# Splitting the decay products of a Mamba-2 scan into two fp32r parts, built on GpSimd alone

**Profiler page.** How to read it: one execution, slowest core, us unless ns; L and a number is a source line. 1 busy time by engine, 2 the same in 40 slices (tenths; PEclk the granted TensorE clock), 3 DMA queues, 4 the chain that set the end, 5 groups by cost and what they waited for, 6 DMA issues and landing times. The chain is left out here.

```text
span 1863.8 us, 22039 instructions
## 1 busy us (share of the span) xinstructions
PE 1530.9 (82%) x7021; PEld 1145.1 (61%) x7021; DVE 1044.7 (56%) x1514; ACT 759.7 (41%) x1247; POOL 425.4 (23%) x456
## 2 busy tenths in 40 slices
PE   6998975797979858968499999973985399999980
PEld 5796655686868657844376766641563376666750
DVE  4643972646454652135376676737435577767644
ACT  4335632545444462032355555521102255555530
POOL 2002351212112100020243433321000233444420
PEclk9998977999989978988799999985997599999995
DMA  5100002000000022083499999938114379999946
GB/s 185 47 1 1 1 1 67 12 24 12 23 11 12 1 79 103 1 314 147 173 353 354 358 354 358 357 137 345 73 27 191 120 301 357 365 359 360 351 192 275
DMA packets 87611, 316.87 MB, mean 170 GB/s; under 512 B 23105, under 2 KB 41195, under 8 KB 60408
## 3 DMA queue, kind: packets, MB, share of 16 engines
q1 hardware_dynamic: 67097, 274.04, 38.6%
q0 software_dynamic: 19296, 33.60, 4.8%
q10 hardware_dynamic: 1152, 8.39, 1.1%
HBM read 298.13 MB, written 54.53 MB: 189 GB/s over the span
## 5 line engine op out<-in xcount | busy, mean ns | idle before, releaser
L88 DVE TENSOR_TENSOR w_lo_e<-w_raw,w_hi_e 128x2048 fp32r<-128x2048 f32 x128 | 292.5, 2294 | 131.7 <-ACT w_hi_e L1630 131.6
L1630 ACT ACTIVATE w_hi_e<-w_raw 128x2048 fp32r<-128x2048 f32 x128 | 244.2, 1917 | 83.1 <-DMA w_raw<-in_expert_w 56.6
L1593 PE MATMUL ps<-w,hiddenT_e 128*128 128x512 f32 x512 | 234.5, 601 | 9.7 <-DVE hiddenT_e L1678 9.7
L1612 PE MATMUL ps<-w_hi_e,xT_hi_e 128*128 128x512 f32 x512 | 206.7, 404 | 0.0
L1612 PE MATMUL ps<-w_hi_e,xT_lo_e 128*128 128x512 f32 x512 | 201.2, 393 | 0.0
L1612 PE MATMUL ps<-w_lo_e,xT_hi_e 128*128 128x512 f32 x512 | 200.8, 392 | 0.0
L1593 PEld LDWEIGHTS ps<-w,hiddenT_e 128*128 128x128 f32 x512 | 98.4, 193 | 109.3 <-issue 104.5
L1540 POOL DMA_INDIRECT y_rows<-y_block_e,scatter_rows_e x64 | 65.0, 1016 | 352.2 <-DVE y_block_e L1683 318.0
L88 DVE TENSOR_TENSOR xT_lo_e<-ps,xT_hi_e 128x512 fp32r<-128x512 f32 x132 | 85.1, 686 | 79.4 <-ACT xT_hi_e L1636 79.3
L1641 ACT ACTIVATE y_block_e<-ps 128x512 f32<-128x512 f32 x64 | 38.2, 597 | 195.0 <-PE ps L1593 195.0
L894 PE MATMUL ps<-w_qkv_hi,hT_mix_hi 128*128 128x384 f32 x256 | 89.8, 351 | 26.9 <-DVE w_qkv_lo L88 25.4
(11 more groups left out here) (321 smaller groups left out, 3009.5 us busy)
## 6 DMA issues: line engine op xcount, KB each, us to landing
w_raw<-in_expert_w SPq DMA_DIRECT2D x128, 1024.0 KB, 14.0
w<-in_expert_w SPq DMA_DIRECT2D x64, 1024.0 KB, 9.0
h_rows<-h_ffn SPq DMA_DIRECT2D x16, 512.0 KB, 15.1
y_by_token_mix<-y_rows SPq DMA_DIRECT2D x8, 1024.0 KB, 12.5
w_fourier_dft<-fourier_rows SPq DMA_DIRECT2D x4, 2048.0 KB, 23.8
y_by_token<-y_rows ACTq DMA_DIRECT2D x8, 1024.0 KB, 11.2
w_ssd_raw<-in_w_in SPq DMA_DIRECT2D x5, 1024.0 KB, 5.7
w_qkv_raw<-in_w_in SPq DMA_DIRECT2D x9, 512.0 KB, 4.0
```

The source lines that it names most:

```text
L88: return e.tensor_tensor(out=out, in0=a, in1=b, op=op)
L1593: last = nc.tensor.matmul(g.ps[:, 5 + half, :], hT[:, j, :], w2s[:, s, j, half * HALF:(half + 1) * HALF], start=j == 0, stop=j == 1)
L1612: last = nc.tensor.matmul(g.ps[:, s, :], a[:, s, j, :], b[:, s, :, j, :], start=j == 0 and n == 0, stop=j == KT - 1 and n == 2)
L1630: nc.scalar.activation(wh[:, s, n, :, :], raw[:, s, n, :, :], ACT.Copy).then_inc(whr, 1)
```

**Old kernel.**

| what | value |
|---|---|
| median of 3 executions | 1865.65 us (1864.08 to 1867.89) |
| the profiled execution, its own time | 1865.65 us |
| its span in the profile | 1863.8 us |
| busy: PE / DVE / ACT / POOL | 1530.9 / 1044.7 / 759.7 / 425.4 us |

**Reference program.**

```python
def segsum(a):
    t = a.shape[-1]
    rep = jnp.broadcast_to(a[..., :, None], a.shape + (t,))
    strict = jnp.tril(jnp.ones((t, t), dtype=bool), -1)
    rep = jnp.where(strict, rep, 0.0)
    ss = jnp.cumsum(rep, axis=-2)
    return jnp.where(jnp.tril(jnp.ones((t, t), dtype=bool)), ss, -jnp.inf)
...
    l_mat = jnp.exp(segsum(ac))
    y_diag = jnp.einsum('bclhn,bcshn,bhcls,bcshp->bclhp', cc, bc, l_mat, xc)
...
    y_f = ssd_scan(xs * dt_f[..., None], dt_f * a[0], bh, ch)
    flip = lambda t: jnp.flip(t, axis=1)
    y_b = flip(ssd_scan(flip(xs * dt_b[..., None]), flip(dt_b * a[1]), flip(bh), flip(ch)))
```

**Change tried.**

`dta` is split by VectorE into a part rounded to fp32r (`a_hi`, copied into `ahl[:, 0]`) and the remainder (`ahl[:, 1]`). `a_masked` is now fp32r and its first index is the part, no longer the buffer, so that it has one buffer. GpSimd writes all of it, in four instructions for each chunk (two parts, two directions); ScalarE's share is gone. Each `segsums` now has 8 fp32r matmuls where it had 4 fp32 ones. The two triangles that they multiply with are copied to fp32r once.

```diff
--- before.py
+++ after.py
@@ -569,7 +569,10 @@
         r1, r2 = sb("dt_pos", [P, NC, 16]), sb("dt_abs", [P, NC, 16])
         ex = sb("decays", [P, 384])
         half_mask = lambda gr: g.masks[:, 5 * P + gr:5 * P + gr + 1]
-        am = sb("a_masked", [P, 2, 2, SSD_H, P])
+        am = ctx.enter_context(nc.sbuf_tensor("a_masked", [P, 2, 2, SSD_H, P], F32R))
+        ahl = sb("dta_parts", [P, 2, NC, 16])
+        a_hi = ctx.enter_context(nc.sbuf_tensor("dta_hi", [P, NC, 16], F32R))
+        masks_r = ctx.enter_context(nc.sbuf_tensor("masks_r", [P, 2, P], F32R))
         lm = sb("l_mat", [P, 2, 2, SSD_H, P])
         cb = sb("cb_masked", [P, 2, 2, P])
         xd = sb("x_dt", [P, 2, SSD_W])
@@ -581,8 +584,8 @@
         ss, rs = sb("ssd_sumsq", [P, NC]), sb("ssd_rstd", [P, NC])
         dtm = [g.sem(f"softplus_{n}") for n in ("in", "exp", "ln")]
         ar, cum, exr, wdr = g.sem("dta_ready"), g.sem("cumsums_ready"), g.sem("decays_ready"), g.sem("state_weights_ready")
-        vs = g.sem("dve_ssd_step")
-        amf, amb, seg, lr, mr = g.sem("a_masked_forward_ready"), g.sem("a_masked_backward_ready"), g.sem("segsum_ready"), g.sem("l_exp_ready"), g.sem("m_ready")
+        vs, apr, mkr = g.sem("dve_ssd_step"), g.sem("dta_parts_ready"), g.sem("masks_r_ready")
+        amr, seg, lr, mr = g.sem("a_masked_ready"), g.sem("segsum_ready"), g.sem("l_exp_ready"), g.sem("m_ready")
         cbr, yd, ydr = g.sem("cb_ready"), g.sem("y_diag_ready"), g.sem("y_diag_added")
         xdr, xwr, inc, inr = g.sem("x_dt_ready"), g.sem("x_decayed_ready"), g.sem("state_inc_ready"), g.sem("state_updated")
         yo, yor, cbu = g.sem("y_off_ready"), g.sem("y_off_added"), g.sem("cb_read")
@@ -600,7 +603,6 @@
                 nc.scalar.activation(r2[:], r2[:], ACT.Exp, scale=-1.0).then_inc(dtm[1], 1)
                 act.wait_ge(dtm[1], 1)
                 nc.scalar.activation(r2[:], r2[:], ACT.Ln, bias=1.0).then_inc(dtm[2], 1)
-                act.wait_ge(ar, 1)
                 act.wait_ge(cum, 1)
                 nc.scalar.activation(ex[:], g.ps[:, 7, 0:384], ACT.Exp).then_inc(exr, 1)
                 e4 = ex[:, 0:256].rearrange("p (q c h) -> p q c h", q=4, h=SSD_H)
@@ -615,22 +617,11 @@
                             last = nc.scalar.activation(xw[:, d, cols], xs[:, c, cols], ACT.Copy, scale=e4[:, 2 + d, c, h:h + 1])
                         last.then_inc(xwr, 1)
 
-                def masked(i):
-
-                    wait(act, seg, i - 1)
-                    for h in range(SSD_H):
-                        last = nc.scalar.activation(am[:, i % 2, 0, h, :], mask(M_LE), ACT.Copy, scale=a[:, i, h:h + 1])
-                    last.then_inc(amf, 1)
-
-                masked(0)
-                masked(1)
                 act.wait_ge(wdr, 2)
                 decayed(0)
                 for i in range(NC):
                     if 0 < i < NC - 1:
                         decayed(i)
-                    if 0 < i < NC - 1:
-                        masked(i + 1)
                     act.wait_ge(seg, i + 1)
                     wait(act, yd, i - 1)
                     nc.scalar.activation(lm[:, i % 2, 0].rearrange("p h n -> p (h n)"), g.ps[:, 0:2, :].rearrange("p a n -> p (a n)"),
@@ -652,13 +643,12 @@
                 nc.tensor.matmul(g.ps[:, 7, 256:384], mask(M_ONE), a[:].rearrange("p c n -> p (c n)"), start=True, stop=True).then_inc(cum, 1)
 
                 def segsums(i):
-                    pe.wait_ge(amf, i + 1)
-                    pe.wait_ge(amb, i + 1)
+                    pe.wait_ge(amr, 4 * i + 4)
                     wait(pe, lr, i)
                     for half in range(2):
-                        for d in range(2):
-                            last = nc.tensor.matmul(g.ps[:, half, :], mask((M_GT, M_LT)[d]),
-                                                    am[:, i % 2, d].rearrange("p h n -> p (h n)")[:, half * HALF:(half + 1) * HALF], start=d == 0, stop=d == 1)
+                        for n, (d, part) in enumerate(((0, 0), (0, 1), (1, 0), (1, 1))):
+                            last = nc.tensor.matmul(g.ps[:, half, :], masks_r[:, d, :],
+                                                    am[:, part, d].rearrange("p h n -> p (h n)")[:, half * HALF:(half + 1) * HALF], start=n == 0, stop=n == 3)
                     last.then_inc(seg, 1)
 
                 def cb_products(i):
@@ -671,6 +661,7 @@
                             pe.wait_ge(cbr, 2 * i + 1)
 
                 cb_products(0)
+                pe.wait_ge(mkr, 1)
                 segsums(0)
                 for i in range(NC):
                     if i + 1 < NC:
@@ -702,12 +693,14 @@
 
             @block.gpsimd
             def _(pool):
-                pool.wait_ge(ar, 1)
+                pool.wait_ge(apr, 2)
 
                 def masked(i):
-                    wait(pool, seg, i - 1)
-                    tt(nc.gpsimd, am[:, i % 2, 1], mask(M_GE).unsqueeze(1).to_broadcast([P, SSD_H, P]),
-                       a[:, i, 8:16].unsqueeze(2).to_broadcast([P, SSD_H, P]), ALU.mult).then_inc(amb, 1)
+                    wait(pool, seg, i)
+                    for part in range(2):
+                        for d in range(2):
+                            tt(nc.gpsimd, am[:, part, d], mask((M_LE, M_GE)[d]).unsqueeze(1).to_broadcast([P, SSD_H, P]),
+                               ahl[:, part, i, 8 * d:8 * d + 8].unsqueeze(2).to_broadcast([P, SSD_H, P]), ALU.mult).then_inc(amr, 1)
 
                 def gated(n):
 
@@ -749,6 +742,13 @@
                 tt(V, a[:], dt[:], b3(g.dtb[:, 16:32]), ALU.mult).then_inc(ar, 1)
 
                 dve.wait_ge(ar, 1)
+                step(V.tensor_copy(a_hi[:], a[:]))
+                V.tensor_copy(ahl[:, 0], a_hi[:].bitcast(F32)).then_inc(apr, 1)
+                tt(V, ahl[:, 1], a[:], a_hi[:].bitcast(F32), ALU.subtract).then_inc(apr, 1)
+                for d in range(2):
+                    ins = V.tensor_copy(masks_r[:, d, :], mask((M_GT, M_LT)[d]))
+                ins.then_inc(mkr, 1)
+
                 def start_sum(c):
                     return tt(V, hv(y[:, c, :]), hv(xs[:, c, 0:SSD_W]), bh(g.dskip[:]), ALU.mult)
```

**Outcome.** New time over old: 1.0089, so slower.

The changed kernel takes 1881.72 us (median of 4, 1880.10 to 1886.36) where the kernel before takes 1865.80 us (median of 4): 15.9 us more, ratio 1.0089 with a 95% interval of 1.0067 to 1.0110. The execution that was profiled took 1890.62 us, 8.9 us above that median, so its trace shows a larger loss (span 1888.8 against 1863.8 us) than the timed executions have on average.

What follows compares the result with a forecast made beforehand. The prediction took VectorE, slowed by GpSimd's masking, and the one-buffer loop to bound the scan: 9 us at the start plus 17 us over six chunks, less some 2 us, 24 us slower, 1889.5 us, range 1875 to 1903.

Steps and rivals of the forecast that it cites:

- Step 1: TensorE's segment sums: 8 fp32r matmuls of about 393 ns replace 8 records of 592 ns, 4.7 us become 3.1 per chunk.
- Step 2: One a_masked buffer: GpSimd's masking and the segment sum form a loop of at least 12.9 us; head start lost, about 9 us.
- Step 3: VectorE's SBUF products beside busier GpSimd: about 3 us more per chunk, nearly 16 us instead of 12.7, about 17 us for six.
- The share of six tenths: Of GpSimd's 7 us longer busy time per chunk, about six tenths was taken to fall over VectorE's SBUF products.
- spare time in the stage: Some 2 us taken off the scan stage's forecast loss for spare time elsewhere in it.
- The sum: Scan stage: 9 us at the start plus 17 us for six chunks, 26 us, less some 2 us: 24 us slower.
- The other side: Scan: GpSimd's products overlap VectorE's without cost, TensorE alone sets the pace, about 1860 us; chance of faster 0.05.

**Why the prediction was right in direction and cause, and too large in size.**

The prediction was slower by 24 us, 1889.5 us in a range of 1875 to 1903 us. Measured were 1881.72 us, 15.9 us slower: inside the range, the right way, its size about half again too large.

**The main cause** is that GpSimd's extra products hold up VectorE's. With three idle products per chunk added to the kernel before, that nobody waits for, it became 16.6 us slower, as much as the whole change cost (15.9 us). With the changed kernel's masking left out for chunks 2 to 7 and all its matmuls kept, it took 1859.09 us, 5.3 us less than the kernel before on the same chip, and VectorE's busy time in the stage fell from 127.0 to 99.3 us. In the traces, chunk 1 to chunk 7 grew by 15.7 us, of which 14.9 us are VectorE's busy time. TensorE's lower granted clock adds something at least once (one chunk of 17.33 us, TensorE busy for 17.27 us at 0.53, VectorE for 15.20 us); how much in all was not measured.

The page "SBUF — State Buffer" of the Trainium skill says in its section "Who interferes with whom" that a VectorE instruction with two SBUF inputs contends with a GpSimd instruction that reads SBUF. The trace agrees: the products with both inputs in SBUF went from a median of 692 to 1278 ns (`y` plus `y_off`) and from 1120 to 1479 ns (`l_mat`), and those that read one input from PSUM stayed at 691 ns. The same section says of VectorE's two-port modes that the later instruction fully blocks; for the two-input products here, the four of `l_mat` beside four of GpSimd's, 8.34 us against 8.80 us, look like the same taking of turns.

**Step 1, TensorE saves 1.6 us per chunk.** The size was right where TensorE set the pace: with the masking of chunks 2 to 7 left out in both kernels, every chunk took 11.54 us with fp32, and three of six took 9.93 or 9.94 us with fp32r. The sum of record times, 4.7 and 3.1 us, is too high for both, as records overlap: eight last 3.60 us with fp32 and 2.11 to 2.41 us with fp32r. It was right not to enter the saving in the sum. Even in that pair the fp32r kernel gained only 4.0 us over six chunks, and its longer start and tail (6.2 and 5.6 us) took more than that. With the masking, nothing of it was left: TensorE's busy time in the stage was 105.6 us against 103.0 us, as its granted clock fell from 0.84 to 0.72. Filling the saved time with matmuls by zeros brought the clock to 0.78 and left the kernel 23.3 us behind the kernel before, no better.

**Step 2, masking and segment sum wait for each other: 9 us at the start, and a loop of at least 12.9 us.** The start was sized too high: chunk 1's segment sum came 6.1 us later. The first segment sum began 2.5 us later in the stage (forecast 4 us) and the second lost another 3.5 us (forecast 5 us), as the four products took 8.4 and 8.8 us there, not 9.4 us, and the shorter segment sum between them came back sooner. The loop's length was wrong: three of the six chunks took 11.46 us or less (10.89 to 11.46 us), under the floor of 12.9 us, as four products took 8.8 us and the segment sum 2.1 to 2.4 us. In these short chunks the loop was the last wait, but for 0.8 us at most; TensorE's waits for masking came to 10.5 us in all, 9.0 us of them at the first two segment sums. On the whole the loop did not set the pace: a chunk took 15.4 us on average. And with a second buffer, which breaks the loop and starts chunk 1 within 1.2 us of the old time, the kernel took 1884.10 us, 21.7 us more than the kernel before; its stage was 19.0 us longer than before, where the changed kernel's was 24.3 us longer, as GpSimd's work beside VectorE was the same.

**Step 3, VectorE needs 3 us more per chunk, 17 us in six.** The trace of the profiled execution has 15.7 us. The estimate from one pair of rows, 5.77 us with GpSimd beside it and 2.62 us without, held up. The share of six tenths, by which it went from `l_mat` to all of VectorE's SBUF products, was a guess that came near: `l_mat` has 11.6 us of VectorE's added busy time in the stage and `y` plus `y_off` 9.1 us. The prediction also took off 2 us for spare time in the stage, where the tail grew by 2.6 us.

**The sum.** In the profiled execution the parts are 6.1, 15.7 and 2.6 us, the 24.3 us by which the stage grew, and the forecast was 24 us. That the total agrees so closely is partly luck, as the start was 2.9 us too large in the forecast and the tail 4.6 us too small. The timed executions lost only 15.9 us. The profiled execution was 8.9 us above their median, and there is no trace of an execution with the smaller loss. Where those 8 us differ stays open.

**The other side.** The prediction's strongest way to a faster kernel was 1860 us, if GpSimd's products cost VectorE nothing. With the masking of chunks 2 to 7 left out the changed kernel did take 1859.09 us, so the price came near, though waits for masking went away there too. It was the condition that did not hold.

**What to carry to other kernels.**

Before work goes to GpSimd, look at what VectorE does at that time: here, products on GpSimd that nobody waited for cost 0.8 us each (16.6 us for 21), as VectorE was nearly full and its two-input SBUF products had to take turns with them. A cheaper matmul is worth what the next engine leaves of it, and what prepares its operands must be set against that: even with hardly any masking, 4.0 us over six chunks here and a longer start and tail. Price a lost buffer and a contended engine apart: with the buffer given back the kernel was still 21.7 us slower.

**What the runs showed of the hardware.**

- VectorE's SBUF products of 128x512 took 0.68 to 0.69 us alone and up to 2.38 us beside GpSimd's products of 128x1024. GpSimd's own took 1.89 to 2.34 us. VectorE loses more by the meeting.
- Products of the same size with one input in PSUM (`y_off`) never took over 0.692 us, in either kernel.
- TensorE's granted clock in the stage was 0.84 before, 0.72 after and 0.82 with the masking left out, with the same short matmuls. In the changed kernel it fell after TensorE had waited: from 212.6 us TensorE did nothing for 2.0 us, and in the next 6.4 us the granted clock was 0.56 (0.50 is the lower level, 1.2 GHz); from 229.4 to 242.1 us, with TensorE busy for 11.8 of 12.7 us, it was 1.00. At the lower level the eight fp32r records of a segment sum took 3.78 us, at 2.4 GHz 2.11 to 2.41 us.
